# Three feature sums as two F32R products of a split summand, in a hybrid decoder trunk

### Which function is being tuned?

```python
def rmsnorm(x, w):
    xf = x.astype(jnp.float32)
    y = xf * lax.rsqrt(jnp.mean(xf * xf, axis=-1, keepdims=True) + NORM_EPS)
    return (y * w.astype(jnp.float32)).astype(x.dtype)

def hgrn2_branch(zq, zf, zi, zo, lb, onorm_w):
    ...
    o = rmsnorm(o, onorm_w).reshape(bsz, seqlen, HG_WIDTH)        # sum 1: mean square of o
    ...

def rwkv7_branch(zs, mu, w0, w_up, a0, a_up, g_up, k_k, k_a, r_k, ln_w, ln_b, v_first, v_res):
    ...
    zs = zs + mu * (token_shift(zs) - zs)
    r, k, v, wd, ad, gd = jnp.split(zs, RW_SPLITS, axis=-1)
    ...
    kk = heads((k * k_k).astype(f32))
    kk = kk * lax.rsqrt(jnp.maximum(jnp.sum(kk * kk, axis=-1, keepdims=True), 1e-12))   # sum 2: kk
    ...
    y = y + jnp.sum(r_h * k_h * r_k.astype(f32), axis=-1, keepdims=True) * v_h          # sum 3: bonus
    ...
```

### What does the change do?

Each of the three summands is split: ScalarE copies it to an F32R high part, VectorE subtracts that from the summand into an F32R rest, and TensorE makes two F32R products with an F32R copy of the 0/1 matrix, added up in the same bank. In HGRN the parts use the space of `e_neg` and `e_mid`, in RWKV that of `kbd` and `kb`. In a RWKV pair VectorE mixes k ahead of r and v, and makes kk between them; ScalarE squares kk and copies it ahead of the decay's sigmoid; the passes of the projection around the kk sum are 38 ahead and 53 behind, and not 42 and 45; the bonus is split at level 2 of the inversion loop; VectorE's maximum of the kk sum stands right behind the scan. Three semaphores of RWKV's tail become one, with the same waits.

```diff
             def square(i):
                 act.wait_ge(o_done, i + 1)
                 act.activation(o_sq[:], o_ps[:], ACT.Square).then_inc(sq_ready, 1)
+                act.wait_ge(sq_ready, i + 1)
+                act.activation(sq_hi[:], o_sq[:], ACT.Copy).then_inc(sq_split, 1)
...
+                dve.wait_ge(sq_split, 2 * i + 1)
+                dve.tensor_tensor(sq_lo[:], o_sq[:], sq_hi[:].bitcast(F32), ALU.subtract).then_inc(sq_split, 1)
                 dve.wait_ge(rs_ready, i + 1)
...
                 fill(units * PASSES * KT)
-                pe.wait_ge(sq_ready, i + 1)
-                pe.matmul(mn_ps[:], keep["const"][:, CONST["ones"], :], o_sq[:], start=True, stop=True).then_inc(mean_done, 1)
+                pe.wait_ge(sq_split, 2 * i + 2)
+                pe.matmul(mn_ps[:], ones_r[:], sq_hi[:], start=True, stop=False)
+                pe.matmul(mn_ps[:], ones_r[:], sq_lo[:], start=False, stop=True).then_inc(mean_done, 1)
...
                 split(1)
+                act.wait_ge(kk_ready, p + 1)
+                order.done(act.activation(sq[:], kk[:], ACT.Square))
+                order.wait()
+                act.activation(kk_parts[0], sq[:], ACT.Copy).then_inc(kk_sq, 1)
                 act.wait_ge(lora_done, 3 * p + 4)
                 act.wait_ge(mixed, p + 4)
                 act.activation(lw[:], twin[0][:, 0, :], ACT.Sigmoid, bias=cols[:, W0, :]).then_inc(w_a_ready, 1)
-                act.wait_ge(kk_ready, p + 1)
-                act.activation(sq[:], kk[:], ACT.Square).then_inc(kk_sq, 1)
...
+                    if lv == 2:
+                        act.wait_ge(operands_ready, 2 * p + 2)
+                        act.activation(bonus_parts[0], bonus[:], ACT.Copy).then_inc(bonus_hi, 1)
...
-                for src, dst, tmp, n in ((zc[0], r, cum, 0), (zc[1], k, lw, 1), (zc[2], v, dl, 2)):
-                    order.done(tt(tmp[:], src[:, 0:T], src[:, 1:T + 1], ALU.subtract))
...
+                order.done(shift(1, lw))
+                order.done(shift(0, cum))
                 order.wait()
...
+                order.done(mix(1, lw, k))
+                order.done(shift(2, dl))
                 order.wait()
                 dve.tensor_scalar(kk[:], k[:], cols[:, K_K, :], None, ALU.mult).then_inc(kk_ready, 1)
+                order.done(mix(0, cum, r))
+                mix(2, dl, v).then_inc(mixed, 1)
+                order.wait()
+                dve.wait_ge(kk_sq, p + 1)
+                tt(kk_parts[1], sq[:], kk_parts[0].bitcast(F32), ALU.subtract).then_inc(sum_lo, 1)
 
                 dve.wait_ge(w_a_ready, 2 * p + 1)
                 order.done(dve.tensor_tensor_scan(cum[:], reset[:], lw[:], 0.0, ALU.mult, ALU.add))
                 order.wait()
+                dve.wait_ge(kk_sum, p + 1)
+                dve.tensor_scalar(sq[:], twin[1][:, 1, :], 1e-12, None, ALU.max).then_inc(kk_max, 1)
...
-                dve.wait_ge(kk_sum, p + 1)
-                dve.tensor_scalar(sq[:], twin[1][:, 1, :], 1e-12, None, ALU.max).then_inc(kk_max, 1)
...
+                    if lv == 2:
+                        dve.wait_ge(bonus_hi, p + 1)
+                        tt(bonus_parts[1], bonus[:], bonus_parts[0].bitcast(F32), ALU.subtract).then_inc(sum_lo, 1)
...
-                dense(42)
-                pe.wait_ge(kk_sq, p + 1)
-                pe.matmul(twin[1][:, 1, :], block64, sq[:], start=True, stop=True).then_inc(kk_sum, 1)
-                dense(45)
+                dense(38)
+                pe.wait_ge(sum_lo, 2 * p + 1)
+                pe.matmul(twin[1][:, 1, :], block64_r[:], kk_parts[0], start=True, stop=False)
+                pe.matmul(twin[1][:, 1, :], block64_r[:], kk_parts[1], start=False, stop=True).then_inc(kk_sum, 1)
+                dense(53)
...
-                pe.matmul(twin[1][:, 0, :], block64, bonus[:], start=True, stop=True).then_inc(bonus_sum, 1)
+                pe.wait_ge(sum_lo, 2 * p + 2)
+                pe.matmul(twin[1][:, 0, :], block64_r[:], bonus_parts[0], start=True, stop=False)
+                pe.matmul(twin[1][:, 0, :], block64_r[:], bonus_parts[1], start=False, stop=True).then_inc(bonus_sum, 1)
```

More of the change, by code:

```diff
@@ L404, in phase_hgrn @@
             mem.sb("hg_" + n, [P, T]) for n in ("d_pair", "d_half", "e_pair", "e_half", "qk_pair", "qk_half"))
-        e_mid, e_neg, e_cum, e_last = (mem.sb("hg_" + n, [P, T]) for n in ("e_mid", "e_neg", "e_cum", "e_last"))
+        e_cum, e_last = (mem.sb("hg_" + n, [P, T]) for n in ("e_cum", "e_last"))
+        ones_r = mem.sb("hg_ones_r", [P, P], F32R)
+        (sq_hi, e_neg), (sq_lo, e_mid) = (mem.shared((f"hg_sq_{n}", [P, T], F32R), ("hg_" + e, [P, T], F32))
+                                          for n, e in (("hi", "e_neg"), ("lo", "e_mid")))
         q_mid, q_cum, k_mid, k_last, v_t, o_gate = (
@@ L423, in phase_hgrn @@
             "o_done", "hg_sq_ready", "hg_mean_done", "hg_rs_ready", "hg_y_ready", "hg_y_stored")
-        y_split = sems.sem("hg_y_split")
+        y_split, sq_split = sems.sem("hg_y_split", "hg_sq_split")
         gate_stored, gate_free, y_free = sems.sem("gate_stored", "gate_free", "hg_y_free")
@@ L546, in _ @@
             dve.sem_inc(z_read[1], 1)
+            dve.tensor_copy(ones_r[:], keep["const"][:, CONST["ones"], :])
             branch_params(dve, keep)
@@ L725, in phase_rwkv @@
     DVE_STEPS = 26
-    ACT_STEPS = 2
+    ACT_STEPS = 3
     w_in = k_tiles(io["w_in"][0])
@@ L743, in phase_rwkv @@
         QUADS = N_CHUNKS // 2
-        kb, kbd = (mem.sb("rw_" + n, [P, QUADS, 4, RW_CHUNK]) for n in ("kb", "kbd"))
+        (kb_r, kb), (kbd_r, kbd) = (mem.shared((f"rw_{n}_r", [P, 2, T], F32R), ("rw_" + n, [P, QUADS, 4, RW_CHUNK], F32))
+                                    for n in ("kb", "kbd"))
         ar = mem.sb("rw_ar", [P, N_CHUNKS, 2, RW_CHUNK])
@@ L751, in phase_rwkv @@
         carry = mem.sb("rw_carry", [P, N_CHUNKS, P])
+        block64_r = mem.sb("rw_block64_r", [P, P], F32R)
         x_mat = mem.sb("rw_x_mat", [P, QUADS, 2, RW_CHUNK])
@@ L760, in phase_rwkv @@
         W0, A0, K_K, K_A, R_K, LN_W, LN_B = range(7)
+        kk_parts, bonus_parts = ([a[:, n, :] for n in range(2)] for a in (kbd_r, kb_r))
         quads = lambda a: a[:].rearrange("p (q i t) -> p q i t", i=2, t=RW_CHUNK)
@@ L774, in phase_rwkv @@
             "xm_ready", "xtr_done", "x_ready", "t_done", "t_ready", "xmul_done")
-        akv_done, e_done, carry_done, tail_by_act, tail_by_dve, s_done, s_ready = sems.sem(
-            "akv_done", "e_done", "carry_done", "tail_by_act", "tail_by_dve", "s_done", "rw_s_ready")
+        tail_done, tail_by_act, tail_by_dve, s_done, s_ready = sems.sem(
+            "tail_done", "tail_by_act", "tail_by_dve", "s_done", "rw_s_ready")
         ACT_TAIL, DVE_TAIL = 4, 6
+        PE_TAIL, AKV, E_OF, CARRY = 4, 1, 2, 4
+        sum_lo, bonus_hi = sems.sem("rw_sum_lo", "rw_bonus_hi")
         carry_zeroed = sems.sem("carry_zeroed")
@@ L946, in pair @@
                             split(4)
-                act.wait_ge(akv_done, p + 1)
+                act.wait_ge(tail_done, PE_TAIL * p + AKV)
                 act.activation(vu[halves[1], 0:N_CHUNKS:2, :], twin[0][halves[1], 0, :].rearrange("p (q f) -> p q f", f=P),
@@ L951, in pair @@
                 for h in range(2):
-                    act.wait_ge(e_done, 2 * p + h + 1)
+                    act.wait_ge(tail_done, PE_TAIL * p + E_OF + h)
                     act.activation(gs[halves[0], h, 1:N_CHUNKS:2, FOR_R:, :],
@@ L955, in pair @@
                                    ACT.Copy).then_inc(tail_by_act, 1)
-                act.wait_ge(carry_done, p + 1)
+                act.wait_ge(tail_done, PE_TAIL * p + CARRY)
                 act.activation(of_chunk(carry)[halves[0], :, :, 0:HALF], products_of(twin[0], 1)[halves[0]], ACT.Copy
@@ L1029, in pair @@
                     dve.wait_ge(z_read[n % 2], TURN + UNITS * half + n // 2 + 2)
-                for src, dst, tmp, n in ((zc[0], r, cum, 0), (zc[1], k, lw, 1), (zc[2], v, dl, 2)):
-                    order.done(tt(tmp[:], src[:, 0:T], src[:, 1:T + 1], ALU.subtract))
+                shift = lambda u, tmp: tt(tmp[:], zc[u][:, 0:T], zc[u][:, 1:T + 1], ALU.subtract)
+                mix = lambda u, tmp, dst: dve.scalar_tensor_tensor(dst[:], tmp[:], mus[:, u, :], zc[u][:, 1:T + 1], ALU.mult, ALU.add)
+                order.done(shift(1, lw))
+                order.done(shift(0, cum))
                 order.wait()
[L1033 to L1037, removed]
+                order.done(mix(1, lw, k))
+                order.done(shift(2, dl))
                 order.wait()
                 dve.tensor_scalar(kk[:], k[:], cols[:, K_K, :], None, ALU.mult).then_inc(kk_ready, 1)
+                order.done(mix(0, cum, r))
[3 more added lines that the diff above has]
+                tt(kk_parts[1], sq[:], kk_parts[0].bitcast(F32), ALU.subtract).then_inc(sum_lo, 1)
                 dve.wait_ge(w_a_ready, 2 * p + 1)
@@ L1096, in pair @@
                         split(3)
-                dve.wait_ge(akv_done, p + 1)
```

(15 more changed lines are left out.)

### What did one profiled run look like?

One profiled execution on the slowest core, in us unless ns is written; L12 is line 12 of the kernel. 1 busy time (PEld: TensorE's weight loads), 2 busy tenths in 40 slices (PEclk: granted clock), 3 DMA queues, 4 the chain that ended last, 5 costly groups with the idle time before them and its releaser, 6 DMA issues.

```text
span 2719.5 us, 39968 instructions
## 1 busy us (share of the span) xinstructions
PE 2564.1 (94%) x15677; PEld 1715.6 (63%) x15677; DVE 1106.2 (41%) x1605; ACT 801.8 (29%) x986; POOL 103.9 (4%) x136
## 2 busy tenths in 40 slices
PE   7999999999999999999999999799988889888896
PEld 6888888887777777777788877343333333333342
DVE  5333333344556555556444322332323322333334
ACT  6333334433334443344222222111111111112112
POOL 0000000000000000000000000000000000000000
PEclk9999999999999999999999999799999999999998
DMA  5333333332322223223654532999999999999995
GB/s 167 103 98 108 108 105 95 101 101 73 96 69 64 79 79 89 59 80 86 217 152 142 176 109 110 387 421 421 422 422 422 422 421 422 422 421 422 422 421 214
DMA packets 312381, 594.38 MB, mean 219 GB/s; under 512 B 17098, under 2 KB 238918, under 8 KB 260550
## 3 DMA queue, kind: packets, MB, share of 16 engines
q1 hardware_dynamic: 303372, 559.71, 56.2%
q0 software_dynamic: 8912, 33.22, 3.2%
HBM read 578.02 MB, written 24.64 MB: 222 GB/s over the span
## 4 chain that ended last, share of the span: by engine, by line
PE 72%; DMA 18%; DVE 4%; issue 2%; ACT 2%; SPq 0%; DVEq 0%; ACTq 0%
PE in_z L160 34%; DMA ex_w_up<-in_expert_w_up_dram 17%; PE bank L2335 10%; PE bank L2362 4%; PE mg_z_rw L151 1%; PE mg_z_rw L150 1%; PE mg_z_rw L152 1%; PE in_z L151 1%; PE in_z L150 1%; PE in_z L152 1%; PE rw_b L1266 1%; PE rw_b L1257 1%; PE bank L2322 1%; DVE in_lo L192 1%; PE bank L2323 1%
## 5 line engine op out<-in xcount | busy, mean ns | idle before, releaser
L160 PE MATMUL in_z<-xn_hi,in_lo 128*128 128x512 f32 x1440 | 585.4, 407 | 0.0
L160 PE MATMUL in_z<-xn_hi,in_hi 128*128 128x512 f32 x1440 | 575.6, 400 | 5.9 <-DVE in_lo L192 4.4
L160 PE MATMUL in_z<-xn_lo,in_hi 128*128 128x512 f32 x1440 | 562.6, 391 | 0.0
L2335 PE MATMUL bank<-ex_w_gate,ex_xt_sb 128*64 128x512 f32 x768 | 356.6, 613 | 57.9 <-DMA ex_w_up<-in_expert_w_up_dram 57.9
L192 DVE TENSOR_TENSOR in_lo<-in_raw,in_hi 128x2048 fp32r<-128x2048 f32 x122 | 286.5, 2348 | 300.5 <-ACT in_hi L187 184.2
L2337 PE MATMUL bank<-ex_w_up,ex_xt_sb 128*64 128x512 f32 x768 | 357.5, 614 | 0.0
L160 PEld LDWEIGHTS in_z<-xn_hi,in_hi 128*128 128x128 f32 x1440 | 270.7, 188 | 70.1 <-issue 14.3
L160 PEld LDWEIGHTS in_z<-xn_hi,in_lo 128*128 128x128 f32 x1440 | 270.4, 188 | 62.5 <-issue 5.0
L160 PEld LDWEIGHTS in_z<-xn_lo,in_hi 128*128 128x128 f32 x1440 | 270.4, 188 | 61.4 <-issue 5.7
L2335 PEld LDWEIGHTS bank<-ex_w_gate,ex_xt_sb 128*64 128x64 f32 x768 | 104.1, 141 | 279.6 <-issue 279.6
L2362 PE MATMUL bank<-ex_w_down,const 128*64 128x512 f32 x512 | 228.8, 600 | 2.4 <-ACT const L2248 0.6
(11 more groups left out here) (487 smaller groups left out, 3417.6 us busy)
## 6 DMA issues: line engine op xcount, KB each, us to landing
ex_w_down<-in_expert_w_down_dram SPq DMA_DIRECT2D x128, 1024.0 KB, 21.2
ex_w_gate<-in_expert_w_gate_dram SPq DMA_DIRECT2D x96, 1024.0 KB, 21.4
ex_w_up<-in_expert_w_up_dram SPq DMA_DIRECT2D x96, 1024.0 KB, 25.5
in_raw<-in_w_in_dram SPq DMA_DIRECT2D x91, 1024.0 KB, 5.7
in_raw<-in_w_out_dram SPq DMA_DIRECT2D x32, 512.0 KB, 4.6
ex_w_gate0b<-in_expert_w_gate_dram SPq DMA_DIRECT2D x16, 1024.0 KB
ex_w_up0b<-in_expert_w_up_dram SPq DMA_DIRECT2D x16, 1024.0 KB
rt_then_ex_w<-in_expert_w_gate_dram SPq DMA_DIRECT2D x16, 1024.0 KB
```

The lines of the kernel that those rows point to most:

```text
L160: return pe.matmul(out, w[:, k, :], x[:, k, :], start=(n == 0), stop=(n == PASSES * KT - 1), skip_group_check=True)
L2335: pe.matmul(gate_up[low, :], x_t[:, k, halves[u]], w_gate[n][u][:, j, :], start=start, stop=stop, skip_group_check=True)
```

### What were the times without the change?

| what | value |
|---|---|
| time, median of 3 | 2718.67 us (2718.04 to 2720.47) |
| profiled execution: its own time / its span | 2721.2 us / 2719.5 us |
| TensorE (PE) busy over the span | 2564.1 us, 94% |
| VectorE (DVE) / ScalarE (ACT) busy | 1106.2 us, 41% / 801.8 us, 29% |
| stage of HGRN2, 20 to 585 us | PE busy 560.02 us of 565.00, granted clock 1.00 |
| stage of RWKV-7, 640 to 1350 us | PE busy 702.14 us of 710.00, granted clock 1.00; DVE 395.29, ACT 283.83 |
| L685 (HGRN mean square), records of one half product | x16, median 592 ns |
| L1214 (kk sum) | x16, median 592 ns |
| L1321 (bonus sum) | x16, median 645 ns |

### What did the forecast say?

Both branch stages were taken as bound by TensorE at clock 1.00; 9.6 us from 24 sums, minus 3, plus 1, minus 1.3, made 6.3 us less. Forecast 2712.3 us, range 2708.5 to 2715.5.

### Faster or slower?

Change in run time: +1.5%.

The changed kernel takes 2762.4 us, median of four runs (2760.09 to 2764.66), against 2719.57 us for the kernel before, measured beside it: ratio 1.0154, 95% interval 1.0142 to 1.0167. It is 43 us slower.

A forecast was written before the change was run, and what follows sets the result against it.

The forecast's parts named there:

- moving passes of the projection: RWKV pairs: the longer filling of 53 passes behind the kk sum gives back perhaps 1 us of the new waits.
- the price of a wait: RWKV pairs: TensorE's new waits counted by length, some 0.4 us in each pair, 3 us in all.
- What a split sum saves: Three sums, HGRN and RWKV: 0.86 us in float32 against 0.46 in two F32R products, 0.40 saved on each of 24.
- The wait for kk's rest: RWKV's kk sum: TensorE comes early and would wait some 0.4 us in each pair, 3 us in all.
- HGRN's last head: End of HGRN, unfilled: TensorE already waited 1.2 us for the square; copy and subtraction add about 1.3 us.
- The bonus split and the added work of ScalarE and VectorE: RWKV's bonus is split where VectorE idled 1.5 to 2 us at each step; both engines otherwise have room.
- The other side: RWKV pairs: TensorE waits 1.5 us or more for kk's rest, then late decays; costs 12 us, about 2722; no own chance.

### Why was the prediction wrong?

The kernel was forecast at 2712.3 us, with 4 chances in 100 for a loss; it came out at 2762.4 us.

- **The step that failed: moving passes of the projection was counted as free filling.** The passes are TensorE's matmuls of the wide projection, and a unit is 48 of them that share one weight tile. The change places 38 passes ahead of the kk sum and 53 behind it, where it was 42 and 45, and the prediction took the 53 as a small gain of 1 us. With the 8 passes behind the transposes these are 99 passes in a pair ahead of the products of the chunks (32 small products ahead of the pair's inversion), where it was 95. Passes 97 to 99 belong to a third unit, whose weights ScalarE and VectorE split only after they have copied what those transposes made. TensorE works in program order, so in each pair it stood 4.07 to 5.50 us with ready products behind the late pass, 34.2 us in all against 4.4 before. That is the main cause: with 50 passes in place of 53, and nothing else changed, the kernel took 2708.35 us; with 51 it took 2749.35 us; and the kernel before, its float32 sums kept, took 2766.59 us once 49 passes in place of 45 stood there.
- **The clock was left out of the price of a wait.** The prediction priced each wait by its length alone. In the third pair the granted clock was 0.54 in the 6 us of work behind the wait, and the 32 products took 3.79 us where they had taken 2.06. That pair grew by 5.9 us, while its wait grew by 3.7.
- **What a split sum saves was right in RWKV.** The gap around a float32 sum was put at 0.86 us and two F32R products at 0.46, 0.40 us for a sum. The bonus sum with the pass between taken off measured 0.97 us in float32 and 0.57 us split, 0.40 us less. With 50 passes a pair took 85.3 to 85.6 us against 86.2: 0.8 us for its two sums. That this is just twice 0.40 is in part luck: in the third pair a gap of 0.24 us ahead of the transposes went, and the stretch around the longer wait for the next unit's weights (0.84 us, and 0.42 before) grew by 0.22 us. The Trainium skill, page "FP8 and Floating Point Precision", section "TensorE Precision Notes", says that a true float32 product makes four passes through the array; the trace comes near: 0.86 us is 3.7 times the 0.23 us of an F32R pass.
- **The wait for kk's rest, the subtracted part of its summand, came at about the forecast size.** It was put at 0.4 us in each pair; the changed kernel waited 3.5 us in seven pairs. It hangs on the same count: four passes fewer ahead of the sum, and four fewer at the pair's end, bring TensorE early. With 50 passes behind the sum, where the end has only one fewer, it was gone, and with 51 too.
- **HGRN's last head: right in the wait, short in the rest.** The wait for the mean square's operand was expected to grow by 1.3 us and went from 1.2 to 2.6. The half clock behind it, in two of three executions with that wait, was not foreseen; it cost 1.6 us. With HGRN's sum put back to float32 (and 50 passes) the kernel took 2708.92 us against 2708.35, so the eight sums of HGRN, put at 3.2 us, gave 0.6 us, which is within the spread.
- **The bonus split and the added work of ScalarE and VectorE cost nothing** that shows, as forecast: the kernel with 50 passes contains all of it.
- **The other side was named with the wrong mechanism.** The strongest loss that was thought of, kk's rest and late decays for 2722 us, was neither the cause nor near the size.

With 50 passes the gain over the kernel before is 11.3 us in the medians, more than the 9.6 us forecast for all 24 sums. The profiled spans differ by 13.0 us; the kernel before was profiled in an execution 1.6 us above its median. The traces show 9.4 us of it at the first product of the experts' stage (1722.3 against 1731.7 us). The seven distances between pair starts make 5.6 of these. Another 2.6 us come in the last pair, around TensorE's first passes of the merge, in the kernel before and then with 50 passes:

```profile
1326.17 0.77 PE L1359 MATMUL in_z<-y_hi,in_hi 128*128 128x512 f32 x1 [2.60 <-issue]
...
1319.23 0.47 PE L1388 MATMUL in_z<-y_hi,in_hi 128*128 128x512 f32 x1 [1.52 <-issue]
```

The kernel before stood 2.60 us and then worked at a granted clock of 0.57 (1326 to 1330 us); with 50 passes it was 1.52 us and 1.00 (1319.2 to 1322 us). From the last small product ahead of the wait to the bonus sum are 7.24 us before and 4.60 with 50 passes. Why that wait is shorter stays open, and so do the 3.6 us that arise within the experts' stage, which the change does not touch.

### What carries over to other kernels?

When independent work is spread as filling over an in-order engine, count it in its own units: a piece that crosses a unit's border brings that unit's wait with it, to a place where other engines may be busy with the very chain that the filling should hide. Before moving any, add up all pieces between the start of the loop body and each critical product, and look up which engine makes the next unit's operand and what stands ahead of it. A shorter product can be worth its full saving, and be lost many times over by one pass on the wrong side.

### What did the runs show of the hardware that was not expected?

The lower clock comes behind short waits too. In the changed kernel, with 51 passes in place of 53, and in the kernel before with 49 in place of 45, TensorE stood for 3.6 to 5.5 us once in each of the eight pairs, in a stage otherwise busy at 1.00. Each of these 24 waits was followed by work at a granted clock of 0.50 to 0.74 over 6 us, and the 32 products behind it took 2.8 to 3.8 us where they had taken 2.06. Whether it falls behind a shorter wait is not fixed: behind the 2.6 us in HGRN's last head it fell in the changed kernel and in the one with 50 passes, and not in the one with 51. Behind 2.60 us in the last pair of the kernel before it fell as well, and behind 0.8 to 2.2 us in the kernel with 50 passes it stayed at 1.00.
